# Four reorderings in a two-layer hybrid block: key sums in PSUM, memory keys by high parts, a half-slab behind the scalings

### What does this kernel compute?

```python
for l in range(DEPTH):
    h = _rms_norm(x, norm_mix_pre[l])
    y = _hybrid_mixer(h, ...)              # attention + gated delta rule (keys are l2-normalised)
    x = x + _rms_norm(y, norm_mix_post[l])
    h = _rms_norm(x, norm_x_pre[l])
    mem_n = _rms_norm(mem, norm_mem[l])
    y = _memory_cross_attention(h, mem_n, w_xq[l], w_xkv[l], w_xo[l])
    x = x + _rms_norm(y, norm_x_post[l])
    h = _rms_norm(x, norm_ffn_pre[l])
    y = _swiglu(h, w_gu[l], w_down[l])
    x = x + _rms_norm(y, norm_ffn_post[l])

def _l2norm(x):
    return x * lax.rsqrt(jnp.sum(x * x, axis=-1, keepdims=True) + EPS)
```

### Which lines change?

Four things change. The sums of squared keys go to 16 columns of PSUM bank 7 and are read from there. The first half-slab of the memory keys is multiplied by all eight high parts of the memory (its own high and low part) and then by the eight low parts; before, each of the eight blocks took its three products in turn. In the norm by tile of the second layer the low part of the first gate half-slab is taken after the scaling of tile 0, together with the one that stood there already. In the cross attention of both layers the low part of the transposed softmax of head 1 comes before the row maximum of head 3.

```diff
+        k_sums = psum[:, 7, 0:16].rearrange("p (c b) -> p c b", c=TILES)
...
-                for i in range(2 if layer == 0 else 0):
-                    wide(("xk", i), mem_gain, (act_copy, ("xk", i)), range(4), {} if i else {k: (mem_low_ready, KT * layer + k + 1) for k in range(KT)})
+                if layer == 0:
+                    o = claim(("xk", 0), (act_copy, ("xk", 0)), range(4))
+                    w = weights_here(HALF_AT[0, "xk", 0, 0])
+                    for k in range(KT):
+                        pe.wait_ge(mem_high_ready, k + 1)
+                        for part in w:
+                            pe.matmul(o[:, 0:S], part[:, k * P:(k + 1) * P], mem_gain[0][:, k, :], start=(k == 0 and part is w[0]), stop=False)
+                    for k in range(KT):
+                        pe.wait_ge(mem_low_ready, k + 1)
+                        mm = pe.matmul(o[:, 0:S], w[0][:, k * P:(k + 1) * P], mem_gain[1][:, k, :], start=False, stop=(k == KT - 1))
+                    mm.then_inc(slots.sem, mark(slots, (("xk", 0), "first")))
+                    wide_half(o[:, S:2 * S], HALF_AT[0, "xk", 0, 1], mem_gain).then_inc(slots.sem, mark(slots, ("xk", 0)))
+                    wide(("xk", 1), mem_gain, (act_copy, ("xk", 1)), range(4))
...
                 def norms_by_tile():
                     dve.wait_ge(pre_loaded, 16 * (3 * layer + 3))
-                    low_parts(ahead("xo", 1))
                     norm_tile("ffn", 0)
                     low_parts(ahead("xo", 2))
...
-                        link(V.tensor_reduce(ss_kq[:, c, 4 * hh:4 * hh + 4], own, AX_X, ALU.add), dve_gdn, ("own_sum", g))
-                    link(V.tensor_scalar(ss_kq[:, c, 0:8], ss_kq[:, c, 0:8], 4 * EPS, None, ALU.add), dve_gdn, ("ss_k", c))
+                        link(V.tensor_reduce(k_sums[:, c, 4 * hh:4 * hh + 4], own, AX_X, ALU.add), dve_gdn, ("own_sum", g))
+                    link(V.tensor_scalar(ss_kq[:, c, 0:8], k_sums[:, c, :], 4 * EPS, None, ALU.add), dve_gdn, ("ss_k", c))
                     link(V.reciprocal(rk_squared[:, c, :], ss_kq[:, c, 0:8]), dve_gdn, ("rk_squared", c))
                     link(V.tensor_tensor(m_scale[:, c, :], beta[:, c, :], rk_squared[:, c, :], ALU.mult), dve_gdn, ("m_scale", c))
...
                 x_max(2)
                 x_normalise(2)
+                xpt_low(1)
                 x_max(3)
-                xpt_low(1)
                 x_normalise(3)
```

### What did one profiled run look like?

One profiled execution on the slowest core, in us unless ns is written; L12 is line 12 of the kernel. 1 busy time (PEld: TensorE's weight loads), 2 busy tenths in 40 slices (PEclk: granted clock), 3 DMA queues, 4 the chain that ended last, 5 costly groups with the idle time before them and its releaser, 6 DMA issues.

```text
span 1053.2 us, 19860 instructions
## 1 busy us (share of the span) xinstructions
PE 1038.0 (99%) x8113; PEld 972.7 (92%) x8114; DVE 579.3 (55%) x1096; ACT 564.6 (54%) x894; POOL 678.2 (64%) x359
## 2 busy tenths in 40 slices
PE   8999999999999999999999999999999999999997
PEld 6999989998898999999999999999989979999996
DVE  6788687445655631223357886893547544212234
ACT  8655854444656544444474568645256554444443
POOL 3988668637794448754478877696378554586442
PEclk9999999999999999999999999999999999999999
DMA  8545435634544666556555545546255355555553
GB/s 305 175 166 181 157 119 166 180 105 153 207 161 139 204 197 193 191 196 190 192 181 180 176 145 181 160 160 167 84 199 199 115 180 182 199 188 193 198 187 115
DMA packets 63337, 183.41 MB, mean 174 GB/s; under 512 B 18576, under 2 KB 19088, under 8 KB 63248
## 3 DMA queue, kind: packets, MB, share of 16 engines
q1 hardware_dynamic: 47936, 172.51, 48.9%
q10 hardware_dynamic: 15312, 9.64, 3.3%
HBM read 179.51 MB, written 2.62 MB: 173 GB/s over the span
## 4 chain that ended last, share of the span: by engine, by line
PE 92%; DVE 3%; ACT 2%; DMA 1%; POOL 1%; issue 0%; SPq 0%; DVEq 0%; POOLq 0%; ACTq 0%
PE psum L552 27%; PE psum L553 27%; PE psum L554 27%; DMA sb_x<-x 1%; PE psum L726 1%; PE psum L778 1%; PE psum L1158 1%; PE psum L949 1%; PE psum L942 1%; PE psum L832 1%; PE psum L656 1%; ACT sb_high L439 0%; DVE sb_conv L2081 0%; DMA sb_raw<-weights 0%; PE psum L922 0%
## 5 line engine op out<-in xcount | busy, mean ns | idle before, releaser
L449 POOL TENSOR_TENSOR sb_low<-sb_raw,sb_high 128x1024 fp32r<-128x1024 f32 x257 | 619.8, 2427 | 288.8 <-ACT sb_high L439 274.3
L439 ACT ACTIVATE sb_high<-sb_raw 128x1024 fp32r<-128x1024 f32 x322 | 340.3, 1061 | 352.4 <-DMA sb_raw<-weights 324.1
L552 PE MATMUL psum<-sb_h_both,sb_high 128*128 128x256 f32 x1640 | 457.1, 279 | 0.8 <-ACT sb_region_b L1402 0.8
L553 PE MATMUL psum<-sb_h_both,sb_high 128*128 128x256 f32 x1640 | 454.1, 277 | 0.0
L554 PE MATMUL psum<-sb_h_both,sb_low 128*128 128x256 f32 x1640 | 454.0, 277 | 0.0
L552 PEld LDWEIGHTS psum<-sb_h_both,sb_high 128*128 128x128 f32 x1640 | 308.6, 188 | 3.0 <-ACT sb_region_b L1402 1.3
L553 PEld LDWEIGHTS psum<-sb_h_both,sb_high 128*128 128x128 f32 x1640 | 308.8, 188 | 0.9
L554 PEld LDWEIGHTS psum<-sb_h_both,sb_low 128*128 128x128 f32 x1640 | 308.8, 188 | 0.0
L449 DVE TENSOR_TENSOR sb_low<-sb_raw,sb_high 128x1024 fp32r<-128x1024 f32 x65 | 85.5, 1315 | 91.5 <-ACT sb_high L439 91.2
L2374 DVE SCALAR_TENSOR_TENSOR sb_sq<-sb_th,psum 128x512 f32<-128x512 f32 x22 | 15.1, 687 | 107.0 <-ACT sb_th L1692 107.0
L2081 DVE SCALAR_TENSOR_TENSOR sb_conv<-psum,sb_param,sb_conv 128x255 f32<-128x255 f32 (+1 forms) x144 | 58.1, 474 | 26.8 <-ACT sb_conv L1480 26.6
(11 more groups left out here) (316 smaller groups left out, 1572.2 us busy)
## 6 DMA issues: line engine op xcount, KB each, us to landing
sb_raw<-weights SPq DMA_DIRECT2D x322, 512.0 KB, 3.4
sb_pre_gain<-pre_gains ACTq DMA_DIRECT2D x6, 512.0 KB, 4.5
sb_post_gain<-post_gains ACTq DMA_DIRECT2D x6, 512.0 KB, 4.5
sb_kx<-mem SPq DMA_DIRECT2D x2, 512.0 KB, 4.4
sb_x<-x SPq DMA_DIRECT2D x1, 1024.0 KB, 10.7
t_dram<-sb_sq ACTq DMA_DIRECT2D x4, 256.0 KB, 3.0
out<-sb_x SPq DMA_DIRECT2D x4, 256.0 KB, 2.1
m_dram<-sb_m ACTq DMA_DIRECT2D x8, 64.0 KB, 2.9
```

What stands on the lines that cost most here:

```text
L439: nc.scalar.activation(high(n), raw[n % RAWS], ACT.Copy).then_inc(high_ready, 1)
L449: eng.tensor_tensor(low[k], raw[k], high(n).bitcast(F32), ALU.subtract).then_inc(low_ready[k], 1)
L552: pe.matmul(out, a[0], b[0], start=start, stop=False, **kw)
L553: pe.matmul(out, a[0], b[1], start=False, stop=False, **kw)
```

### What were the times without the change?

| what | value |
|---|---|
| time, median of 3 runs | 1050.51 us (1050.32 to 1054.72) |
| the profiled execution's own time | 1055.01 us |
| its span | 1053.2 us |
| PE (TensorE) busy | 1038.0 us, 99% |
| PEld (weight load) busy | 972.7 us, 92% |
| DVE (VectorE) busy | 579.3 us, 55% |
| ACT (ScalarE) busy | 564.6 us, 54% |
| POOL (GpSimd) busy | 678.2 us, 64% |
| chain that ended last | PE 92%, DVE 3%, ACT 2%, DMA 1%, POOL 1% |
| HBM | 179.51 MB read, 173 GB/s over the span |

### What happened to the run time?

Run time stayed within half a per cent, up by 0.3%.

The changed kernel takes 1054.97 us (median of 10, 1052.24 to 1057.38), the kernel before in the same comparison 1051.41 us (median of 10, 1050.31 to 1054.84): 3.6 us more, a ratio of 1.003 with a 95% interval of 1.0018 to 1.0042. It is slower, by less than 0.5%.

The account below looks back on a forecast made before the run. TensorE, busy 99% of the span, was taken to bound the kernel, so only its waits count. Terms -0.7 (key sums) and +0.8 (moved low part), others 0, gave +0.1 us: 1050.6 us, range 1048.6 to 1052.4.

Parts of the forecast that it names:

- the key sums: First layer's key normalising: sums read from PSUM let VectorE's epsilon addition pass GpSimd, saving 0.7 us of TensorE's 1.7 us wait.
- the exchange: Cross attention, both layers: two low-part waits summing to 0.7 us, last head's maximum later by about as much: 0.
- strongest way to a slower end: Key wait only moves to the product with beta; later maximum delays transposes 0.6 us per layer: 2.0 us lost, 1052.5 us.
- The moved low part: Second layer's norm by tile: about 0.4 us freed, but two 1.22 us half-slabs stand together; TensorE 0.8 us later.
- The start: Memory keys begun by high parts: the load of x and work behind it bound the start, so TensorE only waits longer: 0.

### Why was the prediction wrong?

I had forecast no change, 1050.6 us with an upper bound of 1052.4; the changed kernel took 1054.97 us against 1051.41. Main cause, in every profiled execution of a kernel that has them: two of the four changes make TensorE wait longer, 1.9 us together by its waits, and without these two the changed kernel took 1052.06 us against 1052.17 of before. Exchanging row maximum and low part in the cross attention costs 1.1 us, moving the half-slab's low part in the second layer 0.8 us. With the key sums and their inverse both kept in PSUM, which takes a third source of waits out of both sides, the changed kernel is 1.53 us slower than the one before (1053.27 against 1051.74). The measured 3.6 us have an interval of 1.9 to 4.4 us, which reaches down to these two; what lies above them depends on the execution (last point below).

Between the forecast and the measurement lie 4.4 us: 1.1 for the exchange, which I had set to 0; 0.7 for the key sums, which I had counted as a gain; 0.9 for the median of three executions that I started from (1050.51 us, where ten gave 1051.41); and 1.7 that no term held.

**The exchange in the cross attention: the term that failed.** I set it to 0, a wait of 0.7 us in two layers against a maximum that comes later by about as much. The first part was right: TensorE's two waits of 0.34 us went. But a wait that is saved there only brings TensorE sooner to the next one. The last head's maximum, exponential and normalising take 2 us in a row on two engines and begin 0.6 us later; TensorE had had an estimated 0.1 us of margin before it transposes their result, and now waited 0.89 us in each layer. Every profile with the exchange shows this wait and none without it. 0.89 - 0.34 = 0.55 us in each layer. I had this as part of the strongest way to a slower end, at 0.6 us a layer.

**The moved low part: right, and so was its size.** I had forecast 0.8 us, a gain of 0.4 from GpSimd's additions and 1.2 lost to two half-slabs in a row. In the profile of the kernel with this alone the wait before the transposes fell by 0.29 us and the wait for the first tile's low parts rose by 1.10, so 0.8 us; its time, 1052.41 us against 1052.17, is too close to tell. The low part had stood in a gap in which VectorE waited for ScalarE and GpSimd anyway; after the move that gap is idle (1.82 us) and the work stands on the path.

**The key sums: the size wrong, the mechanism half shown.** I counted 0.7 us saved of TensorE's 1.7 us of waiting, because an addition that reads its sums from PSUM would pass beside GpSimd's instruction. Nothing was saved: the addition of epsilon fell from 2.21 to 0.17 us and the product with beta, 0.44 us later, rose from 0.17 to 2.20, with the three operations ending at 141.20 and 141.38. TensorE's wait behind them is 0.6 us shorter only because TensorE came to it 0.74 us later (145.43 against 144.69). That PSUM let the addition pass is not shown either: GpSimd's subtraction began at 138.33, ahead of the addition, in the kernel before and at 138.95, just after it, in the changed one. What is shown is the product: with both inputs in SBUF it stood until the subtraction ended (2.20 us), and only with the inverse in PSUM as well did it pass beside GpSimd, in 0.16 us. An estimate of what the sums alone can give: the three operations ended 0.46 us after the subtraction with the addition behind it (140.74 to 141.20) and 0.02 us after it with the product behind it (141.36 to 141.38), so at most some 0.4 us. I had named the second operation and then still counted a part of the gain.

The Trainium skill's page "SBUF — State Buffer" (section "SBUF: two separate sides") states that VectorE and GpSimd share one pair of ports under an exclusive lock, which a VectorE operation needs in a two-port mode, or with two SBUF inputs against a GpSimd operation that reads SBUF, and which is held for the whole instruction by whichever starts first. This case's traces agree: behind a subtraction that had begun, 2.20 us for the product with both inputs in SBUF, 0.16 us with one in PSUM. The addition that stood for 2.21 us has one input in SBUF; no run shows in which mode it ran.

**The start: right, as far as the time tells.** I had set it to 0. The memory keys begun by high parts alone gave a ratio of 0.9994 (0.998 to 1.0008, or -2.1 to +0.8 us). In the changed kernel's profile a weight load that landed at 24.2 instead of 23.4 us went with TensorE being 0.74 us later at the second group of attention scores, but it landed at 24.25 in a kernel without the new start as well. It was late in all four profiles with the new start and in one of four without; whether the new start makes it likelier stays open, and no time shows a loss from it.

**What no term held: executions of one kernel differ by 5 us in the key norms.** Where GpSimd's subtraction begins before VectorE's small operations, VectorE stands for 2.2 us and TensorE for 1.1 to 1.7 us behind it; where that comes to 1.6 or 1.7 us, TensorE's granted clock fell to 1.2 GHz for some 3 us (0.50 of full speed; 1.00 throughout where it was 1.1 or 1.2 us). The stretch around it took 49, 51.6 or 53.5 us. The profile that I argued from was of the last kind (its execution took 1055.01 us), and I took its wait for that of every execution. With key sums and inverse in PSUM this spread is gone: 1050.3 to 1052.32 us for the kernel before. Counting as collided what lies above the ranges of these two kernels (rounded, 1052.5 us before, 1054.3 us after), it was 3 of 10 executions before and 7 of 10 after when the 1054.97 and 1051.41 us were measured; 0.4 of the executions more, at an estimated 2.3 to 4.7 us each (the stretches of 51.5 and 53.5 us against those of 48.9 to 49.2), is 0.9 to 1.9 us, the size of the rest of the 3.6 us. That the change itself raises this share is not shown. The kernel before had 15 of 35 and 8 of 23 executions above 1052.5 us in the two later comparisons; with the exchange alone about 7 of 12 were of that kind (above 1053.6) and with the moved low part alone 3 of 12 (above 1053.3), although these two programs are that of before up to this point.

### What carries over to other kernels?

An operation that fills a gap in front of a wait costs little where it stands (here 0.3 us of 1.2); moved behind the wait it costs nearly its whole length (1.1 us), so look at what ends the idle time before you move it. A wait that is saved counts only if the engine does not come the sooner to its next one: 0.34 us saved, 0.89 us waited. When a small operation waits for another engine, follow the ones behind it to the first that can pass: freeing one does not help while a later one still stands behind the same instruction. And before arguing from one profile, hold its execution's time against the median: a wait in an execution that is 3.6 us above it may not be there in most.

### What was not expected of the hardware?

A 128x8 product on VectorE took 0.16 to 2.39 us by the place of its input and by whether a GpSimd subtraction of 2.4 us was running. TensorE's granted clock stayed at 2.4 GHz after waits of 1.1 and 0.8 us close together and fell to 1.2 GHz after 1.7 and 0.8 us. The four rows of 1 us from 148 to 152 us give up 1.7 us of full clock (0.32 + 0.50 + 0.50 + 0.39), and with a wait that was 0.6 us longer the stretch around them took 53.5 instead of 51.5 us.
